# Hybrid retention and latent attention layer on 8 cores: frequencies and positions moved in front of the first weight slice, row factors in three pieces, the head of attention reordered

## The chip, the cores and the metric

One Trainium2 chip, all 8 NeuronCores, one program on each. Each core computes 128 of the 1024 tokens and recomputes what it needs of the tokens before them; the cores exchange nothing. The time is the device time of the slowest core, in microseconds (us).

## The reference

One decoder layer on x (1024 tokens x 1024 features), in float32:

```python
h = rms_norm(x, g_pre_mix)
q_r, k_r, v_r, g_r, c_q, c_kv, k_pe = split(h @ w_in)   # 4 x 512, 256, 128, 32 columns
o_r = group_norm(retention(rope(q_r), rope(k_r), v_r)) * g_ret_gn     # 8 heads x 64, decaying state
y_ret = silu(g_r) * o_r
q_m = rms_norm(c_q) @ w_uq ; kv = rms_norm(c_kv) @ w_ukv              # latent attention, 8 heads
y_mla = causal_softmax_attention(q_m, [k_nope, rope(k_pe)], v_m)
x = x + rms_norm(concat(y_ret, y_mla) @ w_o, g_post_mix)
u = causal_conv3(rms_norm(x, g_pre_ffn) @ w_up) + conv_b              # 2 x 2816 columns
f = (gelu(gate) * up) @ w_down
x = x + rms_norm(f, g_post_ffn)
e = (p @ w_ple) * sigmoid(x @ w_ple_gate + b_ple_gate)
x = x + rms_norm(e, g_post_ple)
```

rope(x) turns pairs of features by position x frequency; the angles are large (positions up to 5119), so they are brought into the range of the sine by hand.

## The kernel before, in words

Every engine has its program written out by hand, with semaphores between them; nothing is scheduled by a compiler. SP issues nearly all loads, in a fixed order. Where float32 precision is wanted at one-pass speed, an operand is split into a high part (rounded, `ACT` copies it) and a low part (the difference, VectorE or GpSimd), and TensorE makes three passes: high x high, low x high, high x low.

*First projection* (`first_tiles`, `slots`; line 1449). The 1024 tokens are 8 slot tiles of 128. The weights of keys, values and latents (1184 columns) come as 8 slices of 128 features, `w_kvl[0]` to `w_kvl[7]`; slice 0 in two DMAs from ScalarE's queue (lines 784 and 785), the others from SP (`raw`, line 562). ScalarE makes the high part of a slice (`split_w`, line 721), VectorE the low part in two halves (`split_w`, line 1023). Tiles 0 and 1 go together, slice by slice: 18 matmuls to a slice, the six with the slice's low part last. Of x's tiles 0 and 1 GpSimd makes the low parts in three steps (line 667), the last, 512 columns each, for slices 4 to 7. Tiles 2 to 7 follow, 72 matmuls each; tile 2 waits until the banks of tile 0 are read: by VectorE (`key_products`, line 1082) and by ScalarE (`latents`, lines 752 to 758).

*Angles.* VectorE computes them in 18 steps (`angle_step`), each waiting for the one before: two casts of positions, the product with the frequencies (line 1049), twice six steps of range reduction (lines 1056, 1058 and four of line 1060), three last steps (lines 1062 to 1066). The first group has 384 columns (the slots), the second 260 (own queries). Positions, frequencies and the identity come in one DMA, `early` (line 586), behind slice 2. The steps of the first group stand between and behind the halves of slices 2 to 7, three to a slice. ScalarE takes the sines of them (`sines`, line 773) before `latents(0)`; the second group's steps stand behind tiles 0 and 1.

*Own queries and attention's head* (121 to 165 us). Query, gate and latent projections of the own 130 tokens (128 and a halo of 2) run over units. A unit is a 128 x 1024 block of weights; a ring of 10 holds them, and unit u is loaded when unit u - 10 is done (`unit_done`, line 556). VectorE pads the retention queries (`q_pad`, line 1210), then come 8 heads and the halo: score (TensorE, lines 1682 to 1688), maximum (`top`, line 1255), exponential (ScalarE, line 881), inverse of the sum (line 1261), scaling on GpSimd (line 694), turning on TensorE (line 1698), copies of both parts. Between them stand the retention's scores, pair by pair (`score_slots`, line 1610), each waiting for the mask of the pair before (`mask_sT`, line 1172); pairs 1 and 2 with head 2, pair 3 with head 3. Pair 0's scores wait for the padded queries.

*Output projection, feed-forward* (208 to 346 us). 22 blocks of gate and up (16 matmuls each, line 1532), convolution, gelu, and the down projection three blocks later (6 matmuls, line 1824), whose weights are split as above (`part_hi` on ScalarE, line 958; `part_lo` on VectorE, line 1337). 66 units in the order gate, up, down.

*Last stage.* The factors for f's norm, the gate's bias and e's norm are rows of 1024, wanted in all 128 partitions. They come in one DMA that spreads them over the partitions (line 617), issued behind the fourth of the gate's eight units. VectorE waits for it before `f_gained` (line 1388), with `part_lo` of part 23 between the two halves of it; TensorE has 4 warm-up products (`keep_warm(F_WAIT)`), waits for it too and puts the bias into four banks (line 1864). Then x (line 1393), its turning, gate products with parts 22 to 29 (line 1857), sigmoid, e, its norm, out (line 1428), four stores from SP (line 621).

Of the kernel before, what the change touches and what calls it, by code (L numbers as in the profile page):

```python
# [19 lines left out]
P = 128  # L20
# [5 lines left out]
HEADS = 8  # L26
# [13 lines left out]
F_WAIT = 4  # L40
# [20 lines left out]
GAIN_PAD = 8  # L61
CUT = (KVL - RET_WIDTH) // 2
# [40 lines left out]

MOVING = [U_FF + FF_ORDER.index(("down", _j)) for _j in range(FF_TILES)] + [U_PGATE + _k for _k in range(KD)]
# [26 lines left out]
K_POS_ROWS = 0  # L131
K_POS_OWN = K_POS_ROWS + TILES
K_IDENT = K_POS_OWN + OWN
K_FREQ = K_IDENT + P
K_FREQ_RET = K_FREQ + NFREQ
# [14 lines left out]
ANGLE_STEPS = 18  # L150
FIRST_ANGLES = KD - ANGLE_STEPS // 3


def shape_constants():
# [6 lines left out]
    c[:, K_FREQ:K_FREQ + NFREQ] = np.concatenate([ret, mla])[None, :]  # L161
# [68 lines left out]
def place(nc, ctx, io):  # L230
# [20 lines left out]
    m.pos_rows = m.consts[:, K_POS_ROWS:K_POS_ROWS + TILES].bitcast(I32)  # L251
# [18 lines left out]

    assert KD * (GAIN_PAD + KVL) <= RING * UNIT
    m.w_in = nc.alloc_sbuf_tensor_at("w_raw", [P, KD * (GAIN_PAD + KVL)], F32, offset=ring_base)[:, :].rearrange("p (k n) -> p k n", k=KD)
# [277 lines left out]
def sync_program(sp, m):  # L550
# [10 lines left out]
    def raw(k):  # L561
        sp.dma_start(m.w_in[:, k, :], io.w_kvl[k]).then_inc(s.unit_in[k], 16)
# [62 lines left out]
def pool_program(pool, m):  # L625
# [79 lines left out]
    pool.wait_ge(s.row_gains_in, 16)  # L705
# [8 lines left out]
def scalar_program(act, m):  # L714
# [298 lines left out]
    square_e(QUARTERS - 1)  # L1013


def vector_program(dve, m):
# [16 lines left out]
    def angle_step(n):  # L1033
# [8 lines left out]
        step, unit = (n - 3) % 6, (4096.0, 1.0)[(n - 3) // 6] if 3 <= n < 15 else None  # L1042
        magic, pi_below = 1.5 * 2.0 ** 23, 3.1415925
        if nth == 0:
            ins = dve.tensor_copy(m.pos_rows_f, m.pos_rows)
        elif nth == 1:
# [957 lines left out]
```

## Time and profile before

| | |
|---|---|
| median of 2 runs | 376.43 us (375.33 and 377.53) |
| the profiled execution | 376.93 us |
| its span (slowest core, core 7) | 375.2 us; the eight cores 366.1 to 375.2 us |
| TensorE busy | 356.7 us (95%), 2422 matmuls |
| VectorE, ScalarE, GpSimd busy | 215.9, 156.6, 68.5 us |
| DMA | 69.44 MB, mean 185 GB/s |

The span runs from the first to the last instruction of a core; the time holds 1.7 us more around it. A busy TensorE is one with a matmul in flight, not one at its peak. In a row of the timeline a bracket says how long the engine stood idle before the row, and who ended that.

### The profile page before, as it was taken

The page shows a single profiled execution, that of the slowest core. Times are in us where ns is not written, and L with a number is a line of the kernel's source. Part 1 is how long each engine was busy: PE and PEld are TensorE (multiplying, and loading weights), DVE is VectorE, ACT ScalarE, POOL GpSimd, SP SyncE. Part 2 cuts the span into 40 slices and gives each one's busy share as a digit, 9 for nine tenths or more (in the row PEclk, how much of TensorE's full clock was granted, in tenths as well). Part 3 has the DMA queues.
Part 4 walks back from the last instruction along what each step waited for, and adds up shares of the span by engine and source line. Part 5 has one row for each costly group of instructions (what it writes and reads, how often), then busy time and mean ns, then how long its engine had stood idle before and what let it go on. Part 6 is the DMA issues. An engine that isn't in the chain of part 4 may idle for free.

```text
span 375.2 us, 7412 instructions; the slowest of 8 cores (366.1 to 375.2 us)
## 1 busy us (share of the span) xinstructions
PE 356.7 (95%) x2422; PEld 325.8 (87%) x2422; DVE 215.9 (58%) x471; ACT 156.6 (42%) x325; POOL 68.5 (18%) x105
## 2 busy tenths in 40 slices
PE   6999999999999999799999999999999999999592
PEld 5998999999989999578889979999999999997392
DVE  0799980653420547573581355885656665657584
ACT  4565540460310426344561154553443344247253
POOL 2323772532530800221211000000000000000002
PEclk9899989999999989899999989889898988988897
DMA  6996998203000777100000699888989999999601
GB/s 163 316 333 215 273 332 293 76 38 112 2 0 2 237 245 261 60 2 0 3 1 2 187 306 342 255 270 273 301 273 295 290 283 290 280 276 252 210 1 56
DMA packets 19909, 69.44 MB, mean 185 GB/s; under 512 B 2208, under 2 KB 3616, under 8 KB 19744
## 3 DMA queue, kind: packets, MB, share of 16 engines
q1 hardware_dynamic: 19584, 68.36, 58.0%
q10 hardware_dynamic: 288, 0.61, 0.7%
q8 instruction: 20, 0.33, 0.3%
q14 instruction: 17, 0.14, 0.1%
HBM read 68.44 MB, written 0.52 MB: 184 GB/s over the span
## 4 chain that ended last, share of the span: by engine, by line
PE 75%; DMA 7%; DVE 6%; issue 6%; ACT 3%; SPq 1%; DVEq 0%; POOLq 0%; POOL 0%; ACTq 0%
PE banks L1532 27%; PE banks L1449 21%; PE banks L1824 7%; DMA row_gains<-in_row_gains 4%; PE banks L1731 4%; PE banks L1713 3%; DMA w_raw<-in_w_kvl 3%; PE banks L1688 2%; PE banks L1698 2%; PE banks L1802 1%; DVE part L1337 1%; PE banks L1506 1%; PE banks L1682 1%; PE banks L1590 1%; DVE neg_top L1255 1%
## 5 line engine op out<-in xcount | busy, mean ns | idle before, releaser
L1532 PEld LDWEIGHTS banks<-h_own,unit_ring 128*128 128x128 f32 x864 | 110.9, 207 | 1.8
L1532 PE MATMUL banks<-h_own,unit_ring 128*128 128x130 f32 x864 | 111.8, 293 | 0.0
L1449 PE MATMUL banks<-w_kvl,x_part 128*128 128x336 f32 (+1 forms) x504 | 94.0, 347 | 2.3 <-ACT w_kvl L721 2.3
L1449 PEld LDWEIGHTS banks<-w_kvl,x_part 128*128 128x128 f32 x504 | 84.2, 191 | 10.7 <-issue 2.9
L1824 PE MATMUL banks<-part,ffn_inner 128*128 128x512 f32 x88 | 30.1, 436 | 0.2 <-DVE ffn_inner L1361 0.2
L1346 DVE SCALAR_TENSOR_TENSOR conv_acc<-up_normed,gains,conv_acc 128x128 f32<-128x128 f32 x88 | 25.1, 345 | 1.5 <-ACT conv_acc L967 1.4
L1082 DVE SCALAR_TENSOR_TENSOR rope_products<-banks,rstd_x,rope_cos 128x512 f32<-128x512 f32 x8 | 6.0, 750 | 33.7 <-PE banks L1449 33.2
L703 POOL TENSOR_TENSOR rstd_row<-total_row,neghalf 128x1 f32<-128x1 f32 x2 | 1.1, 551 | 131.8 <-DVE total_row L1380 131.8
L958 ACT ACTIVATE part<-unit_ring 128x1024 fp32r<-128x1024 f32 x18 | 18.6, 1050 | 14.9 <-DMA unit_ring<-in_units 13.1
L752 ACT ACTIVATE lat_raw<-banks,rstd_x 128x160 f32<-128x160 f32 x8 | 3.1, 392 | 50.1 <-PE banks L1449 50.1
L1023 DVE SCALAR_TENSOR_TENSOR w_kvl<-w_raw,w_kvl 128x592 fp32r<-128x592 f32 x16 | 14.6, 924 | 11.9 <-ACT w_kvl L721 11.9
L967 ACT ACTIVATE conv_acc<-up_normed,gains 128x128 f32<-128x128 f32 x44 | 19.1, 482 | 4.8 <-DVE up_normed L1333 4.6
L1824 PEld LDWEIGHTS banks<-part,ffn_inner 128*128 128x128 f32 x88 | 17.6, 210 | 3.5 <-issue 0.9
L694 POOL TENSOR_SCALAR probs<-probs,inverse 128x1024 f32<-128x1024 f32 (+1 forms) x9 | 10.1, 1120 | 57.5 <-DVE inverse L1261 57.5
L1337 DVE TENSOR_TENSOR part<-unit_ring,part 128x1024 fp32r<-128x1024 f32 x13 | 15.9, 1220 | 7.4 <-ACT part L958 7.4
L1337 DVE TENSOR_TENSOR part<-unit_ring,part_rows 128x1024 fp32r<-128x1024 f32 x12 | 14.7, 1221 | 8.6 <-ACT part_rows L958 8.6
L974 ACT ACTIVATE gelu<-conv_acc 128x128 f32<-128x128 f32 x22 | 6.8, 310 | 28.7 <-DVE conv_acc L1346 28.6
L958 ACT ACTIVATE part_rows<-unit_ring 128x1024 fp32r<-128x1024 f32 x12 | 12.5, 1054 | 14.5 <-DMA unit_ring<-in_units 14.5
L1824 PE MATMUL banks<-part_rows,ffn_inner 128*128 128x512 f32 x44 | 17.2, 433 | 0.0
L1267 DVE TENSOR_TENSOR probs_T<-banks,probs_T 128x512 fp32r<-128x512 f32 x16 | 10.3, 685 | 9.2 <-ACT probs_T L892 9.2
L1731 PE MATMUL banks<-mix,unit_ring 128*128 128x130 f32 x128 | 15.3, 276 | 0.0
L1731 PEld LDWEIGHTS banks<-mix,unit_ring 128*128 128x128 f32 x128 | 14.7, 190 | 0.2 <-issue 0.2
(228 smaller groups left out, 559.1 us busy)
## 6 DMA issues: line engine op xcount, KB each, us to landing
unit_ring<-in_units SPq DMA_DIRECT2D x98, 512.0 KB, 5.9
w_raw<-in_w_kvl SPq DMA_DIRECT2D x7, 596.0 KB, 13.3
x_row<-in_x_rows SPq DMA_DIRECT2D x8, 512.0 KB, 7.8
x_raw<-in_x_turned SPq DMA_DIRECT2D x6, 512.0 KB, 5.9
row_gains<-in_row_gains SPq DMA_DIRECT2D x1, 1536.0 KB, 15.4
mask_raw<-in_masks SPq DMA_DIRECT2D x1, 640.0 KB, 4.3
consts<-in_consts SPq DMA_DIRECT2D x1, 582.0 KB, 10.1
x_own<-in_x_own SPq DMA_DIRECT2D x1, 520.0 KB, 8.6
```

The costliest lines, as they stand in the source:

```text
L694: pool.tensor_scalar(row, row, m.inverse[0:rows, n:n + 1], 1.0, ALU.mult, ALU.mult).then_inc(s.prob_ready, 1)
L958: act.activation(m.parts[0][i % PARTS], m.ring[:, u % RING, :], ACT.Copy).then_inc(s.part_hi, 1)
L967: act.activation(m.acc[:, j % 2, i, :], m.up[:, j % 2, i, HALO:OWN], ACT.Identity, scale=m.gains[:, C_TAP2 + c:C_TAP2 + c + 1], bias=m.gai ...
L1023: dve.scalar_tensor_tensor(m.w[1][:, k, cols], m.w_raw[:, k, cols], m.w_in[:, k, 0:1], m.w[0][:, k, cols].bitcast(F32), ALU.mult, ALU.subt ...
L1267: dve.tensor_tensor(m.prob_T[1][:, tiles, n % 2, :], src, m.prob_T[0][:, tiles, n % 2, :].bitcast(F32), ALU.subtract).then_inc(s.pT_lo, 1)
L1337: dve.tensor_tensor(m.parts[1][i % PARTS], m.ring[:, MOVING[i] % RING, :], m.parts[0][i % PARTS].bitcast(F32), ALU.subtract).then_inc(s.pa ...
L1346: return dve.scalar_tensor_tensor(acc, z[:, i, HALO - back:OWN - back], m.gains[:, tap + c:tap + c + 1], acc, ALU.mult, ALU.add)
L1449: last = pe.matmul(out, m.x[xi][t][:, k, :], m.w[wi][:, k, a:b], start=(k == 0 and xi + wi == 0), stop=(k == KD - 1 and (xi, wi) == end))
L1532: last = pe.matmul(out, w[:, k, :], acts[:, k, :], start=(k == 0), stop=(k == KD - 1))
L1713: last = pe.matmul(ps[:, 6, 0:2 * P], m.lat_parts[a][:, t, :], m.prob_T[b][:, t, :, :], start=(t == 0 and a + b == 0), stop=(t == TILES - ...
L1731: return pe.matmul(ps[:, MIX_BANKS[b // 2], (b % 2) * OWN:(b % 2 + 1) * OWN], w[:, k * P:(k + 1) * P], m.mix[:, k, :], start=(k == 0 and b ...
L1824: last = pe.matmul(ps[:, 4 + c, :], m.f[a][:, j % F_SLOTS, :], column_half(m.parts[b][j % PARTS], c), start=(j == 0 and a + b == 0), stop= ...
```

## The change

Five edits. (1) The positions of the slots and the frequencies, 56 columns, stand in front of weight slice 0 in memory and come with its first DMA (`w_first`); `early` keeps the own positions, identity and the rest. The first group of angle steps begins behind slice 0 instead of within slice 2, whole steps only behind both halves of a slice, by the list `ANGLES_AFTER`; the own positions' cast goes to the second group, and the groups have 17 steps. (2) The row factors come in three DMAs, one row each, issued ahead of units 21, 33 and 45 of the feed-forward; all waits for them ask for the three; `part_lo` of part 23 stands ahead of the first product; two warm-up products instead of four. (3) A one-column Exp follows the last gate function on ScalarE. (4) At attention's head the maximum of head 0 comes before the padded queries, that of head 1 before the inverse of head 0; the retention's pair 2 goes with head 3, and the masks of pairs 2 and 3 move accordingly. (5) The stores of column blocks 1 and 3 go from ScalarE's queue.

```diff
-F_WAIT = 4
+F_WAIT = 2
+TABLE = 56
+ROW_GAINS_AT = tuple(U_FF + 3 * _n for _n in (7, 11, 15))
-ANGLE_STEPS = 18
-FIRST_ANGLES = KD - ANGLE_STEPS // 3
+ANGLE_STEPS = 17
+ANGLES_AFTER = (2, 3, 3, 2, 1, 2, 2, 2)
...
+    m.w_first = w_in[:, 0:TABLE + GAIN_PAD + KVL]
+    m.pos_rows = w_in[:, 0:TILES].bitcast(I32)
+    m.freq_rows = w_in[:, TILES:TABLE]
+    m.w_in = w_in[:, TABLE:].rearrange("p (k n) -> p k n", k=KD)
...
 sync_program
     for u in range(RING, UNITS):
-        if u == U_PGATE + 4:
+        if u in ROW_GAINS_AT:
+            g = ROW_GAINS_AT.index(u)
             sp.wait_ge(s.mix_sum, 1)
-            sp.dma_start(m.row_gains, io.row_gains.partition_broadcast(P)).then_inc(s.row_gains_in, 16)
+            sp.dma_start(m.row_gains[:, g, :], io.row_gains[g].partition_broadcast(P)).then_inc(s.row_gains_in, 16)
         unit(u)
-    for i in range(QUARTERS):
+    for i in range(0, QUARTERS, 2):
...
 pool_program
-    pool.wait_ge(s.row_gains_in, 16)
+    pool.wait_ge(s.row_gains_in, 48)
 scalar_program
-    first = GAIN_PAD + RET_WIDTH
-    act.dma_start(m.w_in[:, 0, 0:first], m.io.w_kvl[0][:, 0:first]).then_inc(s.w_first_in, 16)
-    act.dma_start(m.w_in[:, 0, first:], m.io.w_kvl[0][:, first:]).then_inc(s.unit_in[0], 16)
+    first = TABLE + GAIN_PAD + RET_WIDTH
+    act.dma_start(m.w_first[:, 0:first], m.io.w_first[:, 0:first]).then_inc(s.w_first_in, 16)
+    act.dma_start(m.w_first[:, first:], m.io.w_first[:, first:]).then_inc(s.unit_in[0], 16)
...
         act.activation(m.silu[:, 2 * half:2 * half + 2, :], halves(ps[:, 3 + half, :]), ACT.Silu).then_inc(s.silu_done, 1)
+    own(act.activation(m.lat_junk[:, 0:1], m.ones[:, 0:1], ACT.Exp))
...
+    for i in range(1, QUARTERS, 2):
+        act.wait_ge(s.out_ready, i + 1)
+        act.dma_start(column_block(m.io.out, i), column_block(m.out, i)).then_inc(s.out_stored, 16)
 vector_program, angle_step
         if nth == 0:
+            dve.wait_ge(s.w_first_in, 16)
+        elif nth == ANGLE_STEPS:
             dve.wait_ge(s.consts_in, 16)
-        else:
+        if nth > 0:
             dve.wait_ge(s.angle_step, nth)
...
         for half in range(2):
             split_w(k, half)
-            if k >= FIRST_ANGLES:
-                angle_step(3 * (k - FIRST_ANGLES) + half)
-        if k >= FIRST_ANGLES:
-            angle_step(3 * (k - FIRST_ANGLES) + 2)
+        done = sum(ANGLES_AFTER[:k])
+        for n in range(done, done + ANGLES_AFTER[k]):
+            angle_step(n)
...
-    early = {1: [lambda: mask_sT(0)], 2: [lambda: mask_sT(1)], 3: [lambda: mask_sT(3)],
+    early = {0: [pad_queries], 1: [lambda: mask_sT(0)], 2: [lambda: mask_sT(1)], 3: [lambda: mask_sT(2)],
              6: [lambda: centre_o(0), lambda: centre_o(1)], 7: [lambda: variance(1)]}
-    late = {2: [gather_halo, lambda: mask_sT(2)],
+    late = {2: [gather_halo], 3: [lambda: mask_sT(3)],
             7: [refine_o, lambda: gate_o(0)], 8: [lambda: gate_o(1)]}
     for n in range(HEADS + 2):
+        if n == 1:
+            top(n)
         if 1 <= n <= HEADS + 1:
             invert(n - 1)
...
-        if n <= HEADS:
+        if n <= HEADS and n != 1:
             top(n)
...
     part_lo(FF_TILES)
-    dve.wait_ge(s.row_gains_in, 16)
+    part_lo(FF_TILES + 1)
+    dve.wait_ge(s.row_gains_in, 48)
...
     for c in range(2):
-        if c == 1:
-            part_lo(FF_TILES + 1)
         dve.wait_ge(s.f_sq, c + 1)
 tensor_program
-    retention = {1: [lambda: score_slots(0)], 2: [lambda: score_slots(1), lambda: score_slots(2)], 3: [lambda: score_slots(3)],
+    retention = {1: [lambda: score_slots(0)], 2: [lambda: score_slots(1)], 3: [lambda: score_slots(2), lambda: score_slots(3)],
...
-    pe.wait_ge(s.row_gains_in, 16)
+    pe.wait_ge(s.row_gains_in, 48)
```

`pad_queries` holds the two products of line 1210 with their wait, word for word.

## Rows read from the trace of the kernel before

**Rows 1.** Cores: span and mean granted clock; the page's part 4, chain by engine.

```profile
core 7: 375.2 us, clock 0.927
...
PE 75%; DMA 7%; DVE 6%; issue 6%; ACT 3%; SPq 1%; DVEq 0%; POOLq 0%; POOL 0%; ACTq 0%
```

**Rows 2.** TensorE in order of time (start, length): twice core 7, then core 0.

```profile
8.58 27.95 PE L1449 MATMUL banks<-w_kvl,x_part 128*128 128x512 f32 x144 [2.26 <-ACT w_kvl L721]
37.19 13.68 PE L1449 MATMUL banks<-w_kvl,x_third 128*128 128x512 f32 x72 [0.66 <-ACT v_rows L758]
...
20.60 14.53 PE L1449 MATMUL banks<-w_kvl,x_part 128*128 128x512 f32 x78 [0.69 <-DVE w_kvl L1023]
```

**Rows 3.** VectorE of core 7 in order of time, 9 to 36 us.

```profile
12.78 2.06 DVE L1023 SCALAR_TENSOR_TENSOR w_kvl<-w_raw,w_kvl 128x592 fp32r<-128x592 f32 x2 [1.72 <-ACT w_kvl L721]
...
18.65 1.44 DVE L1056 TENSOR_SCALAR rope_sin<-rope_cos 128x384 f32<-128x384 f32 x1
...
20.01 1.86 DVE L1023 SCALAR_TENSOR_TENSOR w_kvl<-w_raw,w_kvl 128x592 fp32r<-128x592 f32 x1
...
22.25 0.56 DVE L1060 SCALAR_TENSOR_TENSOR rope_cos<-rope_sin,rope_cos 128x384 f32<-128x384 f32 x1
...
26.58 0.35 DVE L1056 TENSOR_SCALAR rope_sin<-rope_cos 128x384 f32<-128x384 f32 x1
```

**Rows 4.** GpSimd (POOL) of core 7 in order of time, same stretch.

```profile
18.18 1.69 POOL L667 TENSOR_TENSOR x_part<-x_raw,x_part 128x512 fp32r<-128x512 f32 x1 [2.73 <-ACT x_part L727]
19.83 1.41 POOL L667 TENSOR_TENSOR x_part<-x_second,x_part 128x512 fp32r<-128x512 f32 x1
```

**Rows 5.** Attention's head on core 7 in order of time: VectorE, ScalarE, TensorE.

```profile
149.45 1.42 DVE L1210 TENSOR_TENSOR q_pad<-q_cos,consts 64x520 f32<-64x520 f32 x2 [0.53 <-DVE q_cos L1205]
150.90 1.23 DVE L1255 TENSOR_REDUCE neg_top<-banks 128x1 f32<-128x1024 f32 x1
...
162.53 0.76 DVE L1172 TENSOR_TENSOR s_T<-banks,consts 128x260 f32<-128x260 f32 x2
...
152.21 1.28 ACT L881 ACT_TABLE_LOAD   x1 [3.39 <-DVE neg_top L1255]
153.50 1.11 ACT L881 ACTIVATE probs<-banks,neg_top 128x1024 f32<-128x1024 f32 x1
...
149.44 0.85 PE L1688 MATMUL banks<-lat_T,q_lat 128*128 128x512 f32 x3
...
154.85 0.47 PE L1682 MATMUL banks<-pe_T,qp_rows 128*128 128x512 f32 x1 [1.94 <-ACT probs L881]
...
164.93 0.48 PE L1682 MATMUL banks<-pe_T,qp_rows 128*128 128x512 f32 x1
```

**Rows 6.** End of the kernel: chain; SP's queue; VectorE of core 7, then of core 4.

```profile
335.38 15.37 DMA row_gains<-in_row_gains
...
337.10 5.61 SPq L559 DMA_DIRECT2D unit_ring<-in_units  x4
371.65 1.81 SPq L621 DMA_DIRECT2D out<-out_rows  x4
...
344.49 1.22 DVE L1337 TENSOR_TENSOR part<-unit_ring,part 128x1024 fp32r<-128x1024 f32 x1
350.92 0.69 DVE L1388 TENSOR_TENSOR ffn_gained<-banks,row_gains 128x512 f32<-128x512 f32 x1 [5.21 <-DMA row_gains<-in_row_gains]
...
371.10 1.67 DVE L1428 SCALAR_TENSOR_TENSOR out_rows<-ple_gained,rstd_row,x 128x256 f32<-128x256 f32 x4 [0.86 <-POOL rstd_row L703]
...
341.83 0.69 DVE L1388 TENSOR_TENSOR ffn_gained<-banks,row_gains 128x512 f32<-128x512 f32 x1 [1.36 <-DMA row_gains<-in_row_gains]
```

**Rows 7.** Windows of core 7: length; PE, PEld, DVE, ACT, POOL; clock, DMA share, GB/s.

```profile
155.00:160.00 5.00, 5.00 (x25) 3.69 (x25) 3.83 (x7) 1.75 (x3) 2.25 (x2) 0.66 0.00 0
...
230.00:330.00 100.00, 100.00 (x695) 95.48 (x695) 65.50 (x174) 42.20 (x79) 0.00 (x0) 0.87 0.92 284
```

**Rows 8.** DMA issues by line: KB each, median us from issue to landing.

```profile
unit_ring<-in_units SPq DMA_DIRECT2D x98, 512.0 KB, 5.9
```

More of the change, by code:

```diff
@@ L561, in raw @@
     def raw(k):
-        sp.dma_start(m.w_in[:, k, :], io.w_kvl[k]).then_inc(s.unit_in[k], 16)
+        sp.dma_start(m.w_in[:, k, :], io.w_kvl[k - 1]).then_inc(s.unit_in[k], 16)
     def first_slots(part):
@@ L1038, in angle_step @@
         if nth == 0:
+            dve.wait_ge(s.w_first_in, 16)
+        elif nth == ANGLE_STEPS:
             dve.wait_ge(s.consts_in, 16)
-        else:
+        if nth > 0:
             dve.wait_ge(s.angle_step, nth)
-        step, unit = (n - 3) % 6, (4096.0, 1.0)[(n - 3) // 6] if 3 <= n < 15 else None
+        step, unit = (n - 2) % 6, (4096.0, 1.0)[(n - 2) // 6] if 2 <= n < 14 else None
         magic, pi_below = 1.5 * 2.0 ** 23, 3.1415925
@@ L1060, in angle_step @@
             ins = dve.scalar_tensor_tensor(a[:, cols], whole[:, cols], -pieces[step - 2], a[:, cols], ALU.mult, ALU.add)
+        elif n == 14:
+            ins = dve.tensor_scalar(whole[:, cols], a[:, cols], pi_below, -pi_below, ALU.min, ALU.max)
         elif n == 15:
-            ins = dve.tensor_scalar(whole[:, cols], a[:, cols], pi_below, -pi_below, ALU.min, ALU.max)
-        elif n == 16:
             ins = dve.scalar_tensor_tensor(a[:, cols], whole[:, cols], -1.0, whole[:, cols], ALU.mult, ALU.max)
@@ L1205, in vector_program, with pad_queries @@
     own(dve.tensor_tensor(m.q_cos, m.q_cos, m.q_sin, ALU.add))
-    dve.wait_ge(s.pads, 3)
-    inner = m.consts[:, K_INNER:K_INNER + PAIRS * OWN].rearrange("p (r n) -> p r n", r=PAIRS)
-    for z in range(2):
-        rows = slice(z * HEAD_DIM, (z + 1) * HEAD_DIM)
-        dve.tensor_tensor(m.q_pad[rows, :, z, :], m.q_cos[rows], inner[rows], ALU.mult).then_inc(s.q_ready, 1)
+    def pad_queries():
+        dve.wait_ge(s.pads, 3)
+        inner = m.consts[:, K_INNER:K_INNER + PAIRS * OWN].rearrange("p (r n) -> p r n", r=PAIRS)
+        for z in range(2):
+            rows = slice(z * HEAD_DIM, (z + 1) * HEAD_DIM)
+            dve.tensor_tensor(m.q_pad[rows, :, z, :], m.q_cos[rows], inner[rows], ALU.mult).then_inc(s.q_ready, 1)
     def gather_halo():
@@ L1954, in early_columns, with first_slice @@
 def early_columns(pos):
-    pos = pos.astype(np.int32)
-    rows, own = pos.reshape(TILES, P).T, np.tile(pos[FIRST_OWN:], (P, 1))
-    return np.concatenate([rows.copy().view(np.float32), own.view(np.float32), shape_constants()[:, K_IDENT:K_ROT_RET]], axis=1)
+    own = np.tile(pos.astype(np.int32)[FIRST_OWN:], (P, 1))
+    return np.concatenate([own.view(np.float32), shape_constants()[:, K_IDENT:K_ROT_RET]], axis=1)
+def first_slice(pos, w_kvl):
+    rows = pos.astype(np.int32).reshape(TILES, P).T.copy().view(np.float32)
+    freq = [(ROPE_BASE ** (-np.arange(0, d, 2) / d)).astype(np.float32) for d in (HEAD_DIM, ROPE_DIM)]
+    return np.concatenate([rows, np.tile(np.concatenate(freq), (P, 1)), w_kvl[0]], axis=1)
 def core_inputs(a, core, shared):
@@ L1969, in core_inputs @@
     p = a["p"][0, 0, first + SEQ - OWN_TOKENS:first + SEQ].reshape(P, KE, P).transpose(2, 1, 0)
+    shared = dict(shared, w_first=first_slice(pos, shared["w_kvl"]), w_kvl=shared["w_kvl"][1:])
     return dict(shared, x_turned=np.ascontiguousarray(turned), x_rows=np.ascontiguousarray(x.reshape(TILES, P, D_MODEL)),
@@ L1985 @@
               "w_kvl": np.concatenate([pre_mix, kvl.reshape(KD, P, KVL)], axis=2), "units": np.ascontiguousarray(weight_units(a))}
-    shared["row_gains"] = np.concatenate([a[n] for n in ("g_post_ffn", "b_ple_gate", "g_post_ple")])
+    shared["row_gains"] = np.stack([a[n][0] for n in ("g_post_ffn", "b_ple_gate", "g_post_ple")])
     cores = [core_inputs(a, core, shared) for core in range(CORES)]
@@ L1996 @@
     io.x_turned, io.x_rows, io.x_own, io.p_own = dram("x_turned"), dram("x_rows"), dram("x_own"), dram("p_own")
-    io.early, io.masks = dram("early"), dram("masks")
+    io.early, io.masks, io.w_first = dram("early"), dram("masks"), dram("w_first")
     io.consts, io.gains, io.w_kvl, io.units = dram("consts"), dram("gains"), dram("w_kvl"), dram("units")
```

24 lines of the change are left out of this document (10 added, 14 removed).

## The prediction

> **What bounds the kernel now.** I read the cores first, then the chain of waits by engine, then the engines in order of time around the three places that the change touches. The slowest core is core 7 [rows 1]; its chain is TensorE for 75% of the span [rows 1], so what counts is where TensorE stands still, or where the chain leaves it. On core 7 there are four such places, and the change touches all of them. (a) Behind the first two slot tiles TensorE waits 0.66 us for ScalarE's copy of the values; that copy waited for the angle steps on VectorE [rows 2]. On core 0 there is another wait, 0.69 us for the low part of weight slice 3 [rows 2]. (b) At attention's head TensorE waits 1.94 us for the first softmax, which began with a table load of 1.28 us, behind a maximum that VectorE began only after the padded queries [rows 5]. (c) At the end of the feed-forward VectorE waits 5.21 us for the three rows of factors, one DMA that took 15.4 us [rows 6]. (d) Four stores leave SP's queue one after another [rows 6]. Everything else is TensorE back to back.
>
> **The change part by part** (times of core 7 in the profiled execution: span 375.2 us, time 376.93 us, 0.5 us over the median of 376.43; I take the sum off the median).
>
> *Row factors in three pieces.* SP issued the one DMA at 335.38 and it landed at 350.8; VectorE had been free since 345.71, and its product ran at 350.92 [rows 6]. The pieces are issued at units 21, 33 and 45 of the feed-forward's 66, the last about 40 us before they are needed, so this wait goes: 5.2 us. What is late next? VectorE now does the split of part 23 (1.13 us to the next start) before the product instead of between the two products; the order of the same work, so nothing. ScalarE's squares lie beside it: the second ends by 346.8, and the sum that wants it would come at 347.5. TensorE's warm-up is shorter (2 instead of 4) and lies in what was a wait of 3.9 us. From the first row of x on, the last stage is a fixed string of ScalarE and VectorE work: it moves up whole. The four last units are issued from 337.10 to 342.7 [rows 6], and land 5.9 us later [rows 8], by 348.6; ScalarE wants the first of them only behind two pieces of the new x, after 350. Minus 5.2. On other cores the wait was shorter (1.36 us on core 4 [rows 6]); core 7 stays the slowest by this sum, as its neighbours lose 3 to 4.6 us as well.
> What the pieces cost where they go: each is 512 KB, as much as a unit. The DMA engines are 0.92 busy there at 284 GB/s [rows 7], so a piece takes 1.8 us and is made up later out of the 8% that is free. A unit is issued when the one ten before it is done, and lands 5.9 us later [rows 8]; three units are 38 matmuls (twice 16, and 6), and 695 take 100 us [rows 7], so ten units are some 18 us of TensorE, 12 us more than a unit needs. ScalarE meets the units earlier than TensorE does and will wait up to 1.8 us more three times, with some 10 us in hand before TensorE feels it. Zero; from 0 to +1.
>
> *Attention's head.* Before: query padding 149.45 to 150.87, maximum 150.90 to 152.13, table load, exponential 153.50 to 154.70, TensorE's third score at 154.85 [rows 5]. After: the first scores are done at 150.3 [rows 5], so the maximum runs 150.3 to 151.5; the table is loaded behind the last gate function at 148.8, while ScalarE had nothing to do; exponential 151.55 to 152.75. What is late next is the padding: 151.5 to 152.9, so TensorE's masked scores of pair 0 start at 153.0 and not at 152.2, and its third score at 153.6. I followed the same string on with the durations of these rows (maximum 1.23, mask 0.76) and of their neighbours in the same view (a score 2.1, turning a head's probabilities 0.9, a pair's scores 0.65, POOL's scaling 1.1): masks 0, 1 and 2 end at 154.9, 157.8 and 162.25, where the last one of before ended at 163.3 [rows 5] after one that now comes later. The last pair scores then start at 162.35 and the fifth score at 163.0, against 164.93 [rows 5]. From there TensorE is full. Minus 1.9. Bounds: -0.6 (only the maximum's earlier start survives, another wait holds the rest) and -2.9 (the whole 1.94, and the low clock behind it too: 0.66 granted from 155 to 160 [rows 7]).
>
> *Start: frequencies and positions with the first weight slice, steps from slice 0 on.* The angle steps need 0.35 us (one input) or 0.56 (two), and 0.1 more as each waits for the one before [rows 3]. Seventeen instead of eighteen, so the whole string is shorter by one cast of 0.2, and two steps fall into VectorE's idle stretch before slice 1. But ahead of slice 3's low part there now stand eight steps instead of four. Count from the end of slice 1's splits, 14.84 [rows 3]: steps 2 to 4, 0.45 + 0.45 + 0.66 = 1.6; slice 2, 1.6 (two at 0.75 and the tail); steps 5 to 7, 3 x 0.66 = 2.0; slice 3, 1.6. That is 21.6. In this stretch POOL does its two differences of x, 18.18 and 19.83 [rows 4]. Of before it can be read what that costs VectorE: the step at 18.65 took 1.44 where its like later took 0.35, the split at 20.01 took 1.86 against 0.83 [rows 3], 2.1 in all. The same two POOL operations still stand there: 23.7, and with 0.2 for the pair of POOL operations beside slice 1, 23.9, against 21.87 before. When does TensorE want it? On core 0 the row that waits for this very slice has 78 matmuls behind it, 14.53 us; core 7's first stretch ends at 36.53, so it passed that point at 22.0 [rows 2]. It will wait 1.9 to 2.0 us there. The later slices are in time (by 1 us for slice 4, 2 and more behind it), and VectorE ends its steps so far ahead of TensorE's new end, 38.5, that the wait of 0.66 goes. 2.0 - 0.66 = +1.3. Bounds: -0.66 (slice 3 is in time after all) and +2.9 (the clock falls in the new wait, below). The 28 KB more in front of the first slice are 0.1 us at 284 GB/s; ScalarE takes that slice only after two pieces of x. The own positions' cast moves into the second group, where VectorE has idle time.
> The Trainium skill has a rule on this ("SBUF — State Buffer", Who interferes with whom): VectorE instructions with two SBUF inputs and GpSimd instructions that read SBUF exclude each other for a whole instruction. The rows agree in kind (1.44 for 0.35); by whole instructions the two POOL operations would cost 2.8 us and not 2.1, and the sum would be 0.7 us worse. I keep the rows.
>
> *Stores on two queues.* VectorE's four last pieces come 0.40 us apart, SP's issues 0.47 apart [rows 6]; the last went out 0.3 us after it was ready. With two queues it goes at once: -0.25, from 0 to -0.4.
>
> Sum: -5.2 - 1.9 + 1.3 - 0.25 = -6.05; 376.43 - 6.05 = 370.4 us, 1.6% faster.
>
> **The rivals.**
> A. *The earlier steps do what they are there for*: VectorE and POOL interleave better than I count, slice 3 is in time, the 0.66 goes, and core 0's 0.69 too. Speaks for it: three steps fall into idle time. Against: the count above, which is late by 2.0. -5.2 - 1.9 - 0.66 - 0.25 = -8.0: 368.4 us.
> B. *Attention's head gives back half.* The padding now stands on TensorE's path; if the masks behind it hold TensorE longer, 1.0 is left of 1.9: 371.3 us.
> C. *The clock falls in the new wait.* On core 7 a wait of 1.94 us in attention was followed by a granted clock of 0.66 [rows 7], a part of it at 1.2 GHz instead of 2.4. If the wait at slice 3 brings the lower level for as long as that, TensorE loses up to 1.6 more: 372.0 us. The Trainium skill ("TensorE: Matmul & The Clock Gate", HAM oscillation) has it so as a rule: idle stretches between bursts throttle the clock.
> D. *The pieces starve the feed-forward (slower than before).* All 128 partitions read the same row. If a piece holds the queue for a third of 15.4 us, 5.1 us, and the stream has no slack to make it up, three pieces cost 15.4: 370.4 + 15.4 = 386 us. It decides from the point at which a unit lands over 18 us after issue. Against it: the 15.4 us of the one DMA include the units in flight ahead of it and those issued beside it.
> E. *The gate's last units are late in its place*: if they land 15 us after issue instead of 5.9, ScalarE waits 4 us at the end: 374.4 us. Against it: 1.5 MB less in the queue ahead of them.
>
> **How the numbers follow.** Forecast 0.48, A 0.23, B 0.13, C 0.11, D 0.02, E 0.03. The median of the slowest core also moves with the clock that each core is granted (366.1 to 375.2 us between cores; 375.33 and 377.53 in two runs), by about 1 us. The range goes from 367.0 (below A) to 373.2 (above C) and leaves out D, E and the tails. A change of 2%, 7.5 us, is about what a measurement of this kernel can tell from none; it ends at 368.9. Faster by over 2%: most of A and a tail of the forecast, 0.28. Slower by over 2%: D, 0.02. Within: 0.70.
>
> **What would show it.** Right: no row of the product that waits for the row factors, and VectorE's sum of squares directly between the two products, without a split there; the exponential of head 0 without a table load in front and at about 151.5 plus the shift; a TensorE row of 78 matmuls on every core that waits 1 to 2 us for the split of slice 3 (VectorE's w_kvl), and none for the values behind it. Wrong: no such wait at slice 3 (then A); ScalarE's waits for units growing by more than 2 us a piece, or a TensorE wait for a unit (D, E); a clock under 0.9 between 25 and 30 us (C); a TensorE wait of over 2 us for the padded queries or masks (B).

## The result, and the profile after

The changed kernel takes 369.99 us (median of 11 runs), the kernel before on the same chip 375.35 us (median of 10). The ratio is 0.9866, with a 95% interval from 0.9839 to 0.9893: 1.3% faster, some 5.0 us (4.0 to 6.0). Forecast were 370.4 us and 1.6%. But in both profiles of this section TensorE's granted clock falls in the feed-forward. The experiments ran on three chips whose profiles do not show that, and on the one of them where the changed kernel ran again it is 0.5% slower than the kernel before. That is the main result of this study. On two of those chips some executions were 19 to 45 us longer, with the cores of one die or both at mean clocks of 0.81 to 0.92, and all comparisons leave them out.

The profiled execution takes 370.41 us; its slowest core is now core 3 (368.9 us), and core 7 went from 375.2 [rows 1] to 365.9. First the cores (span, mean granted clock), then the chain by engine, from part 4 of the profile's page.

```profile
core 3: 368.9 us, clock 0.930
...
core 7: 365.9 us, clock 0.938
```

```profile
PE 90%; DVE 3%; issue 2%; DMA 2%; ACT 1%; DVEq 0%; POOLq 0%; POOL 0%; SPq 0%; ACTq 0%
```

TensorE holds 90% of the chain where it held 75%. Next, TensorE's first tiles, in order of time: core 7, then core 0, then core 3; beside them stand [rows 2].

```profile
7.87 14.08 PE L1461 MATMUL banks<-w_kvl,x_part 128*128 128x512 f32 x66 [1.71 <-ACT w_kvl L725]
22.36 14.21 PE L1461 MATMUL banks<-w_kvl,x_part 128*128 128x512 f32 x78 [0.42 <-DVE w_kvl L1031]
36.51 3.69 PE L1461 MATMUL banks<-w_kvl,x_third 128*128 128x512 f32 x19
...
22.40 14.21 PE L1461 MATMUL banks<-w_kvl,x_part 128*128 128x512 f32 x78 [1.42 <-DVE w_kvl L1031]
...
9.44 28.82 PE L1461 MATMUL banks<-w_kvl,x_part 128*128 128x512 f32 x144 [3.49 <-ACT w_kvl L725]
```

The row of 78 that waits for VectorE's low part of slice 3 is there, as forecast, but on five cores of eight, with 0.3 to 1.4 us; cores 3, 4 and 5 pass without a wait (core 3's first tile began late, and its 144 matmuls are one row). The wait ahead of the third slot tile is gone. In before ScalarE had stood still for the last angle step shortly ahead of it, a row of core 7 on which the prediction's reading (a) rests:

```profile
34.49 0.53 ACT L773 ACTIVATE rope_sin<-rope_sin 128x384 f32<-128x384 f32 x1 [2.23 <-DVE rope_cos L1066]
```

At attention's head the exponential's table is loaded behind the last gate function, and head 0's exponential has no load in front (ScalarE of core 7):

```profile
147.65 1.28 ACT L856 ACT_TABLE_LOAD   x1
148.94 0.20 ACT L856 ACTIVATE lat_junk<-ones 128x1 f32<-128x1 f32 x1
150.56 1.11 ACT L886 ACTIVATE probs<-banks,neg_top 128x1024 f32<-128x1024 f32 x1 [1.41 <-DVE neg_top L1266]
```

Then VectorE at the end of core 7, where [rows 6] had a wait of 5.21 us for the row factors.

```profile
342.60 0.69 DVE L1400 TENSOR_TENSOR ffn_gained<-banks,row_gains 128x512 f32<-128x512 f32 x1
343.38 0.21 DVE L1394 TENSOR_SCALAR total_row<-sum_f 128x1 f32<-128x1 f32 x1
343.52 0.68 DVE L1400 TENSOR_TENSOR ffn_gained<-banks,row_gains 128x512 f32<-128x512 f32 x1
344.47 1.28 DVE L1405 SCALAR_TENSOR_TENSOR x<-ffn_gained,rstd_row,x_rows 128x256 f32<-128x256 f32 x3 [0.27 <-POOL rstd_row L707]
...
357.86 0.78 DVE L1428 TENSOR_TENSOR ple_e<-banks,ple_sigmoid 128x256 f32<-128x256 f32 x2 [1.67 <-ACT ple_sigmoid L1008]
```

No row waits for the factors, and no split stands between the two products. The last row matters below: it starts 0.84 us behind the start of the sigmoid that it reads (357.02), and 0.49 us behind it in kernels with the old start (358.61 and 358.12 in rows_alone, core 7).

The table cuts every profile of this study into the same stretches, each the mean of the eight cores: the first tile's start; from there to the third slot tile; the first to the fifth score; the fifth score to the feed-forward's end on TensorE; from there to the first row of x; x to the first row of the output; and to the end (us). The stretch from the third tile to the first score, 108.6 at the full clock and 109.8 for the first two rows, is left out. The feed-forward's end is the end of its last matmul; every other mark is the start of an instruction.

| kernel | start | to 3rd tile | scores 0-4 | feed-forward | to x | x to output | to end |
|---|---|---|---|---|---|---|---|
| before | 8.15 | 28.53 | 16.73 | 180.6 | 5.30 | 17.58 | 4.09 |
| after | 8.62 | 28.51 | 15.23 | 180.7 | 2.05 | 17.68 | 3.87 |
| rows_alone | 8.27 | 29.05 | 16.80 | 179.2 | 2.37 | 17.38 | 4.13 |
| exp_alone | 8.76 | 28.29 | 15.07 | 169.5 | 5.66 | 18.04 | 4.11 |
| head_alone | 8.41 | 28.77 | 15.52 | 169.2 | 5.31 | 17.79 | 4.10 |
| start_alone | 8.54 | 29.19 | 16.10 | 169.5 | 6.27 | 17.92 | 4.11 |
| after_again | 8.24 | 28.54 | 15.15 | 176.0 | 2.48 | 17.64 | 3.96 |
| rows_in_attention | 8.29 | 28.44 | 15.15 | 169.3 | 2.55 | 17.67 | 3.85 |
| rows_copied | 9.11 | 28.20 | 16.85 | 173.0 | 2.18 | 17.35 | 4.12 |
| steps_later | 8.23 | 28.20 | 15.15 | 176.2 | 2.55 | 17.68 | 3.89 |
| filler | 8.34 | 28.74 | 16.51 | 182.4 | 5.84 | 18.23 | 4.12 |
| filler_rows | 8.20 | 28.58 | 16.57 | 182.4 | 2.40 | 17.35 | 4.28 |
| rows_alone_again | 8.45 | 28.33 | 16.63 | 177.2 | 2.30 | 17.54 | 4.16 |
| all_three | 8.03 | 28.02 | 15.49 | 168.5 | 2.55 | 17.36 | 3.92 |

From before to after the mean span falls from 370.8 to 366.6 us: the row factors give 3.3, attention's head 1.5, the stores 0.2; the start takes 0.5 (the first tile begins later), the last stage 0.1. On cores with an undisturbed clock the last stage, x to output, is 17.35 with the old start and 17.65 with the new one.

### The profile page after: what moved, and what is told of

Read it like the earlier page. It is cut to its first block, busy times and chain, and to the rows that moved or that the text cites. A ratio compares the mean times of both kernels' runs of the same rounds, so it can differ in the third digit from the quotient of the medians.

```text
span 368.9 us, 7408 instructions; the slowest of 8 cores (364.8 to 368.9 us)
## 1 busy us (share of the span) xinstructions
PE 354.1 (96%) x2418; PEld 324.9 (88%) x2418; DVE 215.1 (58%) x470; ACT 157.2 (43%) x326; POOL 68.0 (18%) x105
## 4 chain that ended last, share of the span: by engine, by line
PE 90%; DVE 3%; issue 2%; DMA 2%; ACT 1%; DVEq 0%; POOLq 0%; POOL 0%; SPq 0%; ACTq 0%
PE banks L1544 29%; PE banks L1461 29%; PE banks L1836 9%; PE banks L1743 4%; PE banks L1725 3%; PE banks L1700 3%; PE banks L1710 2%; DMA x_second<-in_x_turned 2%; PE banks L1814 1%; PE banks L1694 1%; PE banks L1518 1%; PE banks L1622 1%; PE banks L1602 1%; DVE part L1350 1%; ACT part L963 1%
## 5 line engine op out<-in xcount | busy, mean ns | idle before, releaser
L1031 DVE SCALAR_TENSOR_TENSOR w_kvl<-w_raw,w_kvl 128x592 fp32r<-128x592 f32 x16 | 14.1, 924 | 10.8 <-ACT w_kvl L725 10.6
```

Of the source, the lines that this page charges most:

```text
L1031: dve.scalar_tensor_tensor(m.w[1][:, k, cols], m.w_raw[:, k, cols], m.w_in[:, k, 0:1], m.w[0][:, k, cols].bitcast(F32), ALU.mult, ALU.subt ...
```

## The experiments

Times compare each kernel with the kernel before on the same chip. The first four ran on one chip, the next four on a second, the last four on a third. The kernel before was timed on each but profiled on none of them; for its feed-forward stand the three experiments that leave the feed-forward as it was (exp_alone, head_alone, start_alone).

**One part of the change at a time, on the kernel before.** The row factors (rows_alone), the early table load (exp_alone), that and the reordering (head_alone), the start (start_alone).

```diff
 # rows_alone
-F_WAIT = 4
+F_WAIT = 2
-        if u == U_PGATE + 4:
+        if u in ROW_GAINS_AT:
-            sp.dma_start(m.row_gains, io.row_gains.partition_broadcast(P)).then_inc(s.row_gains_in, 16)
+            sp.dma_start(m.row_gains[:, g, :], io.row_gains[g].partition_broadcast(P)).then_inc(s.row_gains_in, 16)
 # exp_alone
+    own(act.activation(m.lat_junk[:, 0:1], m.ones[:, 0:1], ACT.Exp))
```

> The kernel before with the row factors alone as in the change: three pieces at units 21, 33 and 45 of the feed-forward, part 23 split ahead of the product, two warm-up matmuls. Theory: from the end of the feed-forward on TensorE to the first row of x takes 1.98 us on every core (3.2 to 7.7 before), nothing is paid in the feed-forward (180.6 us from the fifth score to its end on the mean of the cores, within 0.5), and the time falls by the mean of what the waits were, 3.3 us, or up to 5 where the slowest core had the longest wait. Rival, the pieces cost the stream what they save at the end: the feed-forward takes 182 us or more.

> The kernel before with one line added: an exponential of one column behind the last gate function, so that the table is loaded there. Theory: the first real exponential starts 1.3 us sooner, the padded queries are still in front of the maximum; from the first score to the fifth 16.7 us become 15.4 (mean over the cores), -1.3. Rival, the load was hidden in part, by the wait for the padded queries and the masks: 16.0 or more, and most of the head's gain is the reordering's.

> The kernel before with attention's head as in the change: the exponential's table behind the gates, the padded queries behind the first maximum, mask 2 ahead of mask 3, the two last pair scores together. Theory: from the first score to the fifth 15.2 us on the mean of the cores, as after the whole change, against 16.7 before: -1.5 us of the time, and nothing of it given back later. Rival, what this stretch gives comes back behind it, in the feed-forward's wait for its units: the stretch from the fifth score to the feed-forward's end grows from 180.6 by 1 or more.

> The kernel before with the start alone as in the change: positions and frequencies in front of the first weight slice, 17 steps, the first of them behind slice 0. Theory: no gain and no loss over 0.5 us. TensorE's wait for the values behind the first two tiles (0.5 us on the mean of the cores before) goes, and a wait of the same size for the low part of slice 3 takes its place, longer where the first weights came late, shorter where TensorE was held up or had the lower clock before it. First rival, my forecast of 1.3 us more, from a wait of 1.9 us at slice 3 on every core. Second rival, the wider first transfer delays the start: the first tile then begins at 8.7 us on the mean of the cores, as after the whole change, against 8.15 before, and the time is 0.6 us longer; if that is chance between executions, this run shows 8.1 to 8.3 as the others do.

Measured: rows_alone 1.0111 (1.0087 to 1.0135), so *slower* by 1.1%; head_alone 0.9959 (0.9938 to 0.9979); start_alone 0.9996 (0.9974 to 1.0018); exp_alone has only two executions that can be compared (361.9 and 362.3 us, the kernel before 363.9), so there is no interval, and it is read by its trace. head_alone gives the 1.5 us that were expected of it.

rows_alone was to give 3 to 5 us, and lost 4. The stretch to x is as short as expected (2.37), and the feed-forward takes 179.2 us, against 169.2 to 169.5 in its three companions. In absolute terms that is under the 180.6 of before; what I had not asked is why before takes 180.6. Here are windows of core 7, 230 to 330 us, with the columns of [rows 7], whose second row is before: after, head_alone, rows_alone, in this order.

```profile
230.00:330.00 100.00, 100.00 (x685) 95.53 (x684) 66.31 (x178) 42.94 (x80) 0.00 (x0) 0.86 0.96 298
```

```profile
230.00:330.00 100.00, 99.49 (x752) 93.39 (x750) 73.97 (x198) 49.41 (x91) 0.00 (x0) 1.00 0.99 319
```

```profile
230.00:330.00 100.00, 96.41 (x742) 91.07 (x741) 66.00 (x177) 43.51 (x81) 0.00 (x0) 1.00 0.99 311
```

The third number from the end is the granted clock. Before and after have 0.87 and 0.86; TensorE takes the units slowly, and in before the DMA engines have 8% to spare. In the experiments the clock stays at 1.00 in this stretch, TensorE takes the units 8% faster (752 matmuls for 695), and the DMA engines are full, with or without the pieces. Then each piece delays the units behind it. TensorE waits, in rows_alone on core 7 between 200 and 345 us (us in total, times, longest):

```profile
PE banks L1825 <- DVE part L1339: 6.5, 4, 2.0
PE banks L1825 <- DVE ffn_inner L1363: 1.5, 1, 1.5
PE banks L1533 <- DMA unit_ring<-in_units: 0.4, 1, 0.4
```

VectorE's part needs ScalarE's, and that needs the unit: between 230 and 330 us ScalarE waits 26.0 us in sum for units here, against 16.3 in head_alone, which has the same clock and no pieces. (At the lower clock it is 22.5 us in after and 23.3 in before: there the pieces add nothing, and TensorE is 100% busy in both.) This is rival D, under a condition that I had not tied to it: the clock.

In before, the low clock is one value, in turns with 1.00. Core 7, two windows of 2 us:

```profile
266.00:268.00 2.00, 2.00 (x13) 1.85 (x12) 1.21 (x4) 0.05 (x1) 0.00 (x0) 0.81 0.99 334
...
274.00:276.00 2.00, 2.00 (x18) 1.94 (x17) 1.34 (x2) 1.33 (x3) 0.00 (x0) 1.00 0.78 246
```

The Trainium skill ("TensorE: Matmul & The Clock Gate", Seeing it yourself) names a card's peak-current limiter that takes a whole die to 13/16 of its clock while several cores run dense matmuls; 13/16 is 0.8125, and the 0.81 of the first row agrees. It advises to reckon with that level for a kernel on all cores. In the profiles on three chips, with all eight cores at the same matmuls, 1.00 was granted in this stretch. Both occur, and the better place for a transfer depends on which; what decides between them was not settled, nor whether the first comparison ran on one of these chips.

The head. exp_alone alone brings the scores to 15.07 us; without it the cores with an undisturbed clock take 16.35 (six cores of filler), and the difference, 1.28, is the duration of the table load [rows 5]. Nothing of it is given back in the feed-forward (169.5 and 169.2, and 169.5 in start_alone, which has the old head). The reordering on top gives nothing (15.52, and 15.15 with the whole change; the 0.4 between the two is the stall of VectorE that is told below): TensorE's waits for the probabilities become waits for the padded queries and masks. Core 4 of exp_alone, then core 4 of rows_in_attention, whose head is the changed kernel's:

```profile
150.19 0.47 PE L1683 MATMUL banks<-pe_T,qp_rows 128*128 128x512 f32 x1 [0.66 <-ACT probs L882]
...
155.02 0.72 PE L1611 MATMUL banks<-q_pad,k_T 64*128 64x130 f32 x8 [0.95 <-DVE s_T L1173]
```

```profile
149.06 0.72 PE L1635 MATMUL banks<-q_pad,k_T 64*128 64x130 f32 x8 [0.85 <-DVE q_pad L1234]
...
158.55 0.72 PE L1635 MATMUL banks<-q_pad,k_T 64*128 64x130 f32 x8 [1.28 <-DVE s_T L1194]
```

The start. start_alone changes nothing in the time; from the first to the third tile it takes 29.2 us, its companions 28.3 to 29.1. Its first tile begins at 8.54, its companions' at 8.27 to 8.76: the 0.5 us by which after began later is chance between executions, not the wider transfer (after_again, which has it too, begins at 8.24). But one core shows what the new wait can cost. start_alone, core 4:

```profile
22.78 15.73 PE L1452 MATMUL banks<-w_kvl,x_part 128*128 128x512 f32 x78 [1.90 <-DVE w_kvl L1025]
```

The wait is the 1.9 us of my forecast, and the same 78 matmuls took 14.21 us on after's core 0; the granted clock from 22 to 38 us is 0.89 here and 1.00 there. That is rival C, on one core: core 5 of the same profile waits 1.63 us and keeps 1.00.

**The whole change where the clock is full, and the row factors elsewhere.** after_again is the changed kernel as it is. rows_in_attention fetches the three rows during attention. rows_copied is rows_alone with a source of 128 copies. steps_later moves two angle steps behind slice 3.

```diff
 # rows_in_attention: row_gains[0] and [2] lie in memory of attention (raw masks, qn), [1] in memory never used there
+        if u == U_UV + RING:
+            sp.wait_ge(s.q_ready, 2)
+            sp.wait_ge(s.mask_ready, 3)
+            for g in range(3):
+                sp.dma_start(m.row_gains[g], io.row_gains[g].partition_broadcast(P)).then_inc(s.row_gains_in, 16)
 # rows_copied
-            sp.dma_start(m.row_gains[:, g, :], io.row_gains[g].partition_broadcast(P)).then_inc(s.row_gains_in, 16)
+            sp.dma_start(m.row_gains[:, g, :], io.row_gains[g]).then_inc(s.row_gains_in, 16)
 # steps_later
-ANGLES_AFTER = (2, 3, 3, 2, 1, 2, 2, 2)
+ANGLES_AFTER = (2, 3, 1, 2, 2, 2, 3, 2)
```

> The changed kernel once more, where TensorE may be granted its full clock in the feed-forward, as in the runs of one part each, and not 0.8 to 0.95. Theory: the stream of units is the limit there (169.3 us from the fifth score to the feed-forward's end without the pieces, 179.3 with them), so the changed kernel is not faster but slower than the kernel before, by 10 us in the feed-forward less 3.8 at its end, 1.2 in attention's head and 0.25 in the stores: +4.5 us, ratio 1.012. Where the clock is granted at 0.8 to 0.95 in that stretch, the ratio is again 0.987. Rival, the 10 us came from something that the part alone has and the whole change has not: ratio under 1.

> The changed kernel, with the three rows of factors fetched in attention, where the DMA engines are 0.01 busy, into memory that attention has done with (two pieces) or never used (one); nothing of it is issued in the feed-forward. Theory: the row factors are there in time and cost the stream nothing: the feed-forward takes what it takes without pieces (169.3 us at the full clock, 180.6 at the lower), the stretch to the first row of x 2.0 us. Against the kernel before that is -3.8 -1.2 -0.25 at the full clock: ratio 0.985 to 0.99, and faster than both kernels at either clock. Rival, the feed-forward at the full clock is as slow as with the pieces (178 or more): then not their bytes cost the 10 us, but the shorter wait at its end or the order of the splits.

> The kernel before with the three pieces in the feed-forward, but each piece is read from 128 copies that lie one behind the other in memory, not 128 times from the same row. The bytes written are the same. Theory: a piece costs the stream more than its bytes (1.5 MB at the 320 GB/s of the stretch are 4.9 us, and 10 were lost) because all partitions read one row; with copies the feed-forward at the full clock takes 174 us and not 179. Rival, it is not the reading: 179 again. At the lower clock both show 180.6.

> The changed kernel, with two of the three angle steps behind slice 2 moved back, so that one step stands between the low parts of slices 2 and 3 and not three. Theory: TensorE's wait for the low part of slice 3, 0.5 us on the mean of the cores after the change, is gone on all but one or two, no wait for the values behind the first tiles comes back, and from the first tile to the third x part 28.0 us and not 28.5. Rival, the wait is set by the arrival of the slices and not by the steps: it stays at 0.4 or more on the mean.

Measured: after_again 1.0047 (1.0029 to 1.0065), slower than before, by less than the expected 1.2%, since its feed-forward takes 176.0 us and not 179. rows_in_attention 0.9854 (0.9827 to 0.9881): its feed-forward takes 169.3, what it takes without pieces, though the shorter wait at its end and the new order of the splits are in it. rows_copied 0.9985 (0.9971 to 0.9998), feed-forward 173.0. steps_later 1.0043 (1.0023 to 1.0063), the same as after_again.

rows_in_attention was the test of the cause. SP's queue on core 7 shows why the transfer is free there: after the three pieces nothing leaves the queue for over 50 us.

```profile
150.22 1.35 SPq L634 DMA_DIRECT2D row_gains<-in_row_gains  x3
203.11 6.83 SPq L575 DMA_DIRECT2D unit_ring<-in_units  x7
```

rows_copied splits the price. The bytes written are the same, 1.5 MB, 4.9 us at 320 GB/s. From 169.3 without pieces the feed-forward grows by 3.7 us with copies, and by 6.7 (after_again, same chip, which has the new start and head too) to 9.9 (rows_alone) where all 128 partitions read one row. So a piece from copies costs 1.2 us, from one row 2.2 to 3.3: about half of the price (45% to 63%) is not the bytes but the reading of one row. The medians from issue to landing on core 0 say the same:

```profile
row_gains<-in_row_gains SPq DMA_DIRECT2D x3, 512.0 KB, 13.0
```

```profile
row_gains<-in_row_gains SPq DMA_DIRECT2D x3, 512.0 KB, 7.9
```

The first is rows_alone, the second rows_copied, which ran on another chip. What in the reading of one row costs the time was not tried; into the nearly idle queue of rows_in_attention the same pieces land 5.0 us after issue.

steps_later: the wait for slice 3 is gone on all eight cores (0.8 us on the mean in after_again), and three cores wait in its place, by up to 1.35 us, for VectorE's key products ahead of the third tile, which none did in after_again. From the first tile to the third it takes 28.20 and not 28.54. The steps made that wait. The stretch gains 0.3 us (0.5 were expected), which no time here resolves.

**A slower TensorE, a second look at the pieces, and the parts that help together.** filler is the kernel before with 66 matmuls more, filler_rows is rows_alone with them. all_three is rows_in_attention with the steps of steps_later and two small fills ahead of VectorE's string.

```diff
 # filler, filler_rows: in project(), for the feed-forward's gate and up units
+            if k == 0:
+                for _ in range(again):
+                    pe.matmul(out, w[:, k, :], acts[:, k, :], start=True, stop=True)
 # all_three, at the head of vector_program
+    for i in range(2):
+        dve.memset(m.nothing[:, i:i + 1], 0.0)
```

> The kernel before with 66 matmuls more in the feed-forward: in each of its gate and up units the first matmul is issued once or twice more, with the same result, so that TensorE takes about as long at its full clock as in the profile of before at 0.8 to 0.95. A check on the next run: 66 x 0.22 us are 14 us, so the stretch from the fifth score to the feed-forward's end takes 181 to 184 us and not 169.3, with no wait of TensorE for weights, and the DMA engines are 0.9 to 0.95 busy in it, not 1.00. If it takes more than 190, the clock was lowered as well.

> The same 66 matmuls more, and the row factors in three pieces in the feed-forward. Theory: the pieces cost nothing where TensorE is slow enough to leave the stream room, whatever makes it slow. The same stretch takes what it takes in the run with the matmuls alone (within 1.5 us), the stretch behind it is 3 us shorter, so this kernel is 3 us faster than the one with the matmuls alone, where without the 66 matmuls the pieces made it 4 slower. Rival: a piece costs its 3.3 us by blocking a queue, whatever room there is; then this stretch is 8 to 10 us longer than in the run with the matmuls alone.

> The kernel before with the row factors alone, a second time, perhaps on another chip. It took 179.2 us from the fifth score to the feed-forward's end; the whole change, on another chip, took 175.8. If the difference is the chip's, this run shows 176 here; if it is the kernel's (the whole change starts the stream of the feed-forward's units 1.5 us earlier against the other parts), 179 again.

> The changed kernel with the row factors fetched in attention, one angle step and not three between slices 2 and 3, and two small fills more on VectorE ahead of everything, which move each later instruction of its string by two places. Theory: faster than before by 1.5% (ratio 0.983 to 0.987 at the full clock), the wait for slice 3 gone. The last stage, from the first row of x to the first row of the output, took 17.35 us in every kernel with the old start and 17.65 in every kernel with the new one, though the start has nothing to do there: its VectorE string is one step shorter. If the 0.3 us hang on the place of the instructions in the string, this run shows 17.35 again; if they don't, 17.65.

filler takes 1.0384 (1.0332 to 1.0436) of before, filler_rows 1.0235 (1.0198 to 1.0272): with a slower TensorE the same pieces that cost 1.1% before now give about 1.5%, 371.0 for 376.5 us. (Expected were 3 us; the mean over the cores is 3.4 to x and 0.9 in the stage behind it, where filler's cores show a lower clock after their wait, and the slowest core has more of both.) The feed-forward takes 182.4 us in both, on every core within 0.1. Windows of core 7, filler, then filler_rows:

```profile
230.00:330.00 100.00, 100.00 (x788) 95.60 (x787) 65.01 (x171) 42.07 (x79) 0.00 (x0) 1.00 0.91 280
```

```profile
230.00:330.00 100.00, 100.00 (x788) 95.61 (x787) 64.47 (x171) 42.80 (x80) 0.00 (x0) 1.00 0.97 294
```

The pieces go from 0.91 to 0.97 of the DMA engines, as from 0.92 to 0.96 between before and after, and TensorE feels nothing. So it is the room in the stream that decides, whatever makes it. rows_alone_again took 177.2 us there and 1.0098 (1.0062 to 1.0135): between the 179.2 and the 176.0, its cores from 175.5 to 178.6, so neither the chip nor the rest of the change is shown to be what separates those two.

all_three: 0.9806 (0.9771 to 0.9842), 355.9 us for 362.6, faster than the kernel before by a little more than was expected (0.983 to 0.987). The changed kernel did not run on this chip. Against rows_in_attention the intervals overlap. Its last stage is back at 17.36 us, but its scores went from 15.15 to 15.49. Here is VectorE on core 4 at attention's head, rows_in_attention, then all_three:

```profile
144.18 0.70 DVE L1227 TENSOR_TENSOR q_cos<-q_cos,q_sin 128x520 f32<-128x520 f32 x1
146.36 1.22 DVE L1279 TENSOR_REDUCE neg_top<-banks 128x1 f32<-128x1024 f32 x1 [1.48 <-PE banks L1713]
```

```profile
144.37 0.70 DVE L1230 TENSOR_TENSOR q_cos<-q_cos,q_sin 128x520 f32<-128x520 f32 x1
146.90 1.23 DVE L1282 TENSOR_REDUCE neg_top<-banks 128x1 f32<-128x1024 f32 x1 [1.82 <-PE banks L1716]
```

The score that the maximum reads ended at 146.25 in the first and at 146.44 in the second (145.39 + 0.86 and 145.58 + 0.86, from the same view); the maximum begins 0.11 us behind it in the first, 0.46 in the second. In before, where the string ahead is as long as in all_three, a stall of the same size stands at the same place, right behind the sum `q_cos` (the padded queries begin 0.53 us behind it), and in start_alone, whose string is shorter ahead of it, it is gone (0.17). head_alone has the old start and the new head, and its scores take 15.52 us, as all_three's 15.49. So a stall of 0.35 to 0.4 us hangs on the place in VectorE's string, not on the work. What it is was not tried.

## Why the prediction was right and where it was not

- *Row factors, -5.2.* Right in mechanism at the clock of before: the wait is gone, and the pieces cost nothing in the feed-forward (180.6 and 180.7). The size was read from one core; the mean over the cores is 3.3, and the slowest core changed from 7 to 3. Two things were wrong. The slack was taken from before's profile as if it were the kernel's: it belongs to the granted clock of 0.87. At 1.00 the forecast "zero, from 0 to +1" is 7 to 10 us, and the change as a whole loses 0.5%. And the point from which D decides, "a unit lands over 18 us after issue", was too far off: in rows_alone the units' median is 10.6 us on core 0, and the stream starves already. I had priced a piece at a third of 15.4 us, 5.1; it costs 2.2 to 3.3.
- *Attention's head, -1.9.* Measured 1.5 on the mean and 1.67 on core 7. The cause was half mine: the 1.28 us of the table load are all of it at the full clock, and the rest is the low clock in the wait that went (from 155 to 160 us the clock of core 7 was 0.66 [rows 7], and is 1.00 after). The reordering, which I credited too, moves waits and removes none. Of rival B's sign, a wait of over 2 us for the padded queries or masks, nothing is there: 0.85 and 1.28 us.
- *Start, +1.3.* The term that was mis-sized; it is 0 on the mean (28.53 and 28.51). My count of VectorE's work held: from the end of slice 1's split to the end of slice 3's I counted 9.06 us, core 7 took 8.88 (13.34 to 22.22). But I hung it on the moment at which one core was done with slice 1, 14.84, which was 13.34 in the next execution, and charged a wait of 1.9 to 2.0 to every core. It was 0 to 1.4, mean 0.5, and the wait that goes is as large. The wait of 1.9 exists on one core of start_alone. Two readings beside the sum were wrong, and nothing in it hangs on them. The row of 1.44 us, which I took for an instruction with two inputs, has one; the row with two is the split, 1.86 for 0.83 us. And the two POOL operations last 1.69 and 1.41 us [rows 4], 3.1 in all and not 2.8.
- *Stores, -0.25.* 0.22.
- *Last stage, "a fixed string, moves up whole".* Not whole: 0.3 us later on most cores, by the stall in VectorE's string. I had no term for it.
- *Sum.* -6.05 forecast, about -5.0 measured. Too much was forecast for the row factors, by 1.9 us on the mean, and for the head, by 0.4; for the start a loss of 1.3 was forecast that is not there, and the 0.5 by which the first tile began later is chance. (The mean span fell by 4.2 us, the median time by about 5.)

The range held and the time is within 0.4 us, in part by luck: the two largest errors go opposite ways, and the sum was taken off 376.43, the median of two runs, where ten gave 375.35. And the statement behind its largest term holds at one of two clocks.

## What to carry to other kernels

A slack read from a profile is a slack at the clock of that profile: before moving a transfer into a stream, work out its room at the full clock too, from the matmul count and the GB/s of the stretch. Look for the place where the DMA engines are idle (0.01 busy here, in attention) and pay with memory, not with a stream that is 0.92 busy; that version is faster at the full clock by 1.5% where the other loses 0.5%, and nothing in it depends on the lower clock, though it was not run there. Undo a change part by part: in attention's head the reordering gave nothing, the one line beside it gave all.

## What the runs showed of the hardware

- Two clocks for the same matmuls on eight cores: 0.81 and 1.00 in turns in the feed-forward where before and after were compared first (0.87 and 0.86 over 100 us), 1.00 in the profiles on three chips (0.98 in rows_alone_again, where TensorE waited). The kernel before takes 375 us at the one and 363 to 364 at the other.
- A DMA that writes one row to 128 partitions costs a full stream 1.8 to 2.7 times what the same bytes from 128 copies cost (2.2 to 3.3 us a piece, and 1.2). The two ends of the first come from different chips.
- A wait is paid twice where the clock falls in it. exp_alone, x to output: 17.35 us on core 0, where the stretch to x had taken 3.4 us, 18.46 on core 1, where it had taken 6.8; every core of filler_rows, with 2.4 to x, takes 17.35. The clock need not fall: core 7 of head_alone took 7.0 us to x, kept 1.00 and needed 17.36 to the output. Windows of exp_alone's core 0, then of its core 1:

```profile
334.00:346.00 12.00, 11.64 (x95) 11.16 (x94) 9.08 (x12) 6.99 (x12) 0.00 (x0) 1.00 0.13 42
...
334.00:346.00 12.00, 10.13 (x56) 8.89 (x57) 8.50 (x14) 5.06 (x8) 0.56 (x1) 0.72 0.34 129
```

- VectorE has a stall of 0.35 to 0.4 us at some places of its string; adding or taking two instructions far ahead moves it onto or off the critical path (17.35 or 17.65 us from x to the output, 15.49 or 15.15 in attention's head).
